# A planner's costs, one reserved ring slot and spills piece by piece in a two-layer decoder trunk

## The chip, the cores and the metric

The kernel runs on all 8 cores of one Trainium2 chip, one batch item on each core; the cores exchange nothing. The time is that of the slowest core, in microseconds (us). Of a core's engines five matter here: PE (matmul), DVE and ACT (elementwise), POOL and SP, which here do little but issue DMAs, POOL those that cast f32 to bf16, SP the others.

## The reference

Per batch item x is 2048 positions by 1024 channels. Six sublayers follow each other: FFN, mixer, FFN, FFN, S5, FFN, each wrapped in the same frame.

```python
def sublayer(x, fn, mod_k, g_pre, g_post, res_weight):
    shift, scale, gate = mod_k[:, 0, None, :], mod_k[:, 1, None, :], mod_k[:, 2, None, :]
    h = rmsnorm(x, g_pre) * (1.0 + scale) + shift
    y = rmsnorm(fn(h), g_post)
    return x + res_weight * gate * y

def swiglu(h, w_in, w_out):                  # 1024 -> 2 x 2816 -> 1024
    a, b = jnp.split(h @ w_in, 2, axis=-1)
    return (jax.nn.silu(a) * b) @ w_out

cond = jax.nn.silu(c)
for l in range(DEPTH):                       # DEPTH = 2
    mod = (cond @ ada_w[l] + ada_b[l]).reshape(-1, N_SUB, 3, D_MODEL)
    ...
```

The mixer of layer 0 joins causal pooling and chunked spatial gating. That of layer 1 (S5) is a complex diagonal state-space model over 64 groups of 16 channels, followed by a gated linear unit (GLU): `a * sigmoid(b)` of `gelu(y) @ w_glu`.

## The kernel before, in words

**Halves and sublayers.** The 2048 positions are split into two halves, p = 0 and 1, of 1024. Channels lie on partitions, in 8 blocks of 128. Sublayers are numbered s = 0 to 5; s = 4 is S5. `win(s, p, feed, lo, hi)` is the FFN's first matmul for one half: for each of 22 column blocks m it loads one weight tile and does 32 matmuls of 128x512, after which ACT does the Silu and DVE the product. `wout(s, p, feed)` is the second: eight output blocks j with two weight tiles and 44 matmuls each. `pre_norm` and `post_norm` square x or y on ACT or DVE into `sqt`, sum over the channels with small matmuls `ps<-sqt,consts` on PE, and then scale on DVE and ACT, pre_norm into `HA` (half 0) or `HB` (half 1), the input of win.

**Weights and modulation.** Weights stream through `ring`, five slots (NRING) of 4 KB on each partition. `ring_load` takes the next slot in turn: bf16 weight tiles `ring<-win_r`, `wout_r`, `glu_r` are issued by POOL, f32 modulation tiles `ring<-ada_r` by SP. The modulation vector is a matrix-vector product with ada_w, done on DVE: `mod_tile` multiplies one ring tile by the condition and accumulates (`ring<-ring,cond`, line 473). `mod_feed(rate)` puts such tiles among the work, half a tile or one per m of win and per j of wout. 128 tiles go through the ring, the first 16 through `Ureg` at the start. `mod_fin` finishes a sublayer's modulation once its tiles are done.

**S5.** `s5_setup`, at the start, makes the S5 matrices with many small transposes (`ps<-consts,HB`, line 380). `s5(p)` runs in blocks: `sphase` (small matmuls 64x128), a scan, `yphase` (small matmuls 128x128). It loads its input and matrices by DMA (`xT_sb<-Ud_scr`, `HA<-Kd_scr` or `HB<-Kd_scr`, ...). Win matmuls of another half fill PE between the groups: those of win(3, 1) in s5(0), of win(5, 0) in s5(1). As S5 needs room, `spill(0)` writes half 0 of x to memory before it (`Xs_scr<-xT_sb`) and `reload(0)` reads it back. `load_g` then reads S5's output into `HA` (`HA<-Yd_scr`) for `glu`.

**What sets the order.** No engine's order is written by hand. `Prog.op` records each operation with the pieces of memory (256 bytes) that it reads and writes, a cost, and a class. `Prog.schedule` runs a list scheduler over all of them: each engine takes, of what is planned to be ready, the lowest class (small matmuls of norms, S5 and transposes -1, main matmuls and evacuations 0, the rest 1 or 2), and then the lowest index. Each engine's instructions are emitted in the order so found, with semaphore waits between engines. The costs therefore decide the order, and the order alone is what the chip runs.

Of the kernel before, what the change touches and what calls it, by code (L numbers as in the profile page):

```python
# [48 lines left out]


class View:
    def __init__(self, ap, key, n, space, f32):
        self.ap, self.key, self.n, self.space, self.f32 = ap, key, n, space, f32


class Prog:
# [65 lines left out]
    def schedule(self):  # L122
        ops = self.ops
        n = len(ops)
        succ = [[] for _ in range(n)]
        left = [0] * n
        for o in ops:
            ds = o["deps"] | o["order"]
            left[o["i"]] = len(ds)
            for d in ds:  # L130
                succ[d].append(o["i"])
        ready = [o["tgt"] for o in ops]
        free = {e: 0.0 for e in ENGS}
        future = {e: [] for e in ENGS}
        now = {e: [] for e in ENGS}
        fset = None
        dma_free = 0.0
        for o in ops:
            if left[o["i"]] == 0:
                heap_push(future[o["eng"]], (ready[o["i"]], o["i"]))  # L140
        seq = []
        while len(seq) < n:
            best, be = None, None
            for e in ENGS:
                if now[e]:
# [12 lines left out]
            start = best  # L158
            cost = o["cost"]
            if be == "act" and o["fset"] is not None and o["fset"] != fset:  # L160
                cost += 1283.0
                fset = o["fset"]
            end = start + cost
            free[be] = end
            if o["chan"] is not None:
                dma_free = max(end, dma_free) + o["nbytes"] / 260.0
                done = dma_free + 1900.0
            elif be == "pe":
                done = end + 170.0
            else:  # L170
                done = end
            o["start"], o["done"] = start, done
            seq.append(i)
            for s in succ[i]:
                lat = 0.0 if ops[s]["eng"] == be and o["chan"] is None else 70.0
                if s in ops[s]["order"] or (be == "pe" and ops[s]["eng"] == "pe"):
                    lat = end - done
                if i in ops[s]["order"] and i not in ops[s]["deps"]:
                    lat = end - done
                ready[s] = max(ready[s], done + lat)  # L180
                left[s] -= 1
# [77 lines left out]
class Sb:  # L259
# [6 lines left out]
    def view(self, off, dims, f32, p0, np_):  # L266
        sz = 4 if f32 else 2
        if off % sz:
            raise ValueError("alignment")
        w = self.nbytes // sz  # L270
        e = off // sz
        lo = e + sum(min(0, s * (c - 1)) for s, c in dims)
        hi = e + sum(max(0, s * (c - 1)) for s, c in dims) + 1
        if lo < 0 or hi > w:
            raise ValueError("%s: %d to %d of %d" % (self.name, lo, hi, w))
        ap = bass.AP(self.h[f32], p0 * w + e, [[w, np_]] + [list(d) for d in dims])
        n = 1
        for _, c in dims:
            n *= c
        return View(ap, (self.name, lo * sz, hi * sz), n, "sb", f32)  # L280

    def f(self, off, dims, p0=0, np_=128):
        return self.view(off, dims, True, p0, np_)
# [5 lines left out]
def build():  # L289
# [46 lines left out]
    with st:  # L336
# [31 lines left out]
        def raw(v):  # L368
            return v.ap if isinstance(v, View) else v
# [4 lines left out]

        def mm(o, l, r, start=True, stop=True, cls=0):
            P.op("pe", lambda e: e.matmul(o.ap, l.ap, r.ap, start=start, stop=stop), reads=keys(l, r), writes=keys(o),  # L376
                 cost=max(60.0, r.n / 2.4 + 3.0) * (4 if r.f32 else 1), cls=cls)

        def tr(o, i, ident, cls=-1):
            P.op("pe", lambda e: e.transpose(o.ap, i.ap, ident.ap), reads=keys(i, ident), writes=keys(o), cost=120.0, cls=cls)  # L380
# [1 line left out]
        def act(o, i, func, bias=0.0, scale=1.0, cls=1):  # L382
            r, w = rw([o], [i, bias, scale])
            c = 186.0 + 0.833 * i.n + (93.0 if isinstance(bias, View) else 0) + (93.0 if isinstance(scale, View) else 0)
            P.op("act", lambda e: e.activation(out=o.ap, in_=i.ap, func=func, bias=raw(bias), scale=raw(scale)),  # L385
                 reads=r, writes=w, cost=c, cls=cls, fset=TABLE_SET.get(func))

        def tt(o, a, b, op, cls=1):
            r, w = rw([o], [a, b])
            P.op("dve", lambda e: e.tensor_tensor(out=o.ap, in0=a.ap, in1=b.ap, op=op), reads=r, writes=w,  # L390
                 cost=(a.n + 151) / 0.96, cls=cls)

        def stt(o, a, s, b, op0, op1, cls=1):
            r, w = rw([o], [a, s, b])
# [18 lines left out]
        def dma(q, o, i, chan, batch, nbytes, reads=(), writes=(), cls=1, tgt=0.0):  # L413
            P.op(q, lambda e: e.dma_start(out=raw(o), in_=raw(i)), reads=list(reads) + keys(i), writes=list(writes) + keys(o),  # L414
                 chan=chan, batch=batch, cost=530.0 if q == "pool" else 60.0, nbytes=nbytes, cls=cls, tgt=tgt)

        c_off = [0]

# [28 lines left out]
        def bat():  # L447
            batch_n[0] += 1
            return batch_n[0]

        def ring_load(src, n, f32=False):
            s = ring_n[0] % NRING
            ring_n[0] += 1
            v = (RING.f if f32 else RING.b)(s * 4096, [[1, n]])
            dma("sp" if f32 else "pool", v, src, ("ring", s, f32), bat(), 128 * n * 4)
            return s
# [114 lines left out]
        def evac(bank, j, nn):  # L571
            act(y_at(j, nn), PS(bank), AF.Copy, cls=0)
            q = sq_slot()
            tt(q, PS(bank), y_at(j, nn), ALU.mult, cls=0)
            mm(PS(4 + nn), ones, q, start=(j == 0), stop=(j == 7), cls=-1)
# [12 lines left out]
                    tt(u_at(m, nn), PS(pb), u_at(m, nn), ALU.mult, cls=0)  # L588
                mod_feed(feed)

        def wout(s, p, feed):
            l, sub, _ = ORDER[s]
            f = 0 if sub == 0 else 1
            for j in range(8):
                base = (j % 2) * 2
                for half in range(2):
                    slot = ring_load(d_wout[l, f, j, :, half * 1408:(half + 1) * 1408], 1408)
                    for nn in range(2):
                        for kk in range(11):
                            m = half * 11 + kk  # L600
                            mm(PS(base + nn), rb(slot, kk * 128), u_at(m, nn), start=(m == 0), stop=(m == NM - 1))
                for nn in range(2):
                    evac(base + nn, j, nn)
                mod_feed(feed)

        PI = float(np.pi)
# [273 lines left out]
        def spill(p):  # L880
            b = bat()
            for k in range(8):
                dma("sp", Xs[p][k * 128:(k + 1) * 128, :], X.f(p * 32768 + k * 4096, [[1, 1024]]), "spill", b, 524288,
                    writes=[("Xs", (p * 8 + k) * GRAN, (p * 8 + k + 1) * GRAN)])

        def reload(p):
            for k in range(8):
                dma("sp", X.f(p * 32768 + k * 4096, [[1, 1024]]), Xs[p][k * 128:(k + 1) * 128, :], ("rel", k), bat(), 524288,
                    reads=[("Xs", (p * 8 + k) * GRAN, (p * 8 + k + 1) * GRAN)])

        def s5(p):
# [107 lines left out]
        def glu(yb):  # L999
            for j2 in range(8):  # L1000
                slot = ring_load(d_glu[j2], 2048)
                for nn in range(2):
# [49 lines left out]
        pre_norm(3, 1)  # L1052
        wout(3, 0, 0.0)
        post_norm(3, 0)
        spill(0)
        pre_norm(4, 0)
        win(3, 1, 1.0, 0, 9)
        ssm_in(0)
        s5(0)
        win(3, 1, 1.0, 9, NM)  # L1060
# [1 line left out]
        post_norm(3, 1)  # L1062
        pre_norm(4, 1)
        load_g(0)
        reload(0)
        glu(U)
        ssm_in(1)
        post_norm(4, 0, perm=True, yb=U)
        spill(0)
# [4 lines left out]
        glu(X)  # L1074
        post_norm(4, 1, perm=True, yb=X)
        pre_norm(5, 1, yb=X)
        reload(0)
        wout(5, 0, 0.0)
        win(5, 1, 0.0)
        post_norm(5, 0, store=True)  # L1080
        wout(5, 1, 0.0)
# [71 lines left out]
```

How the kernel before makes its waits and increments, by code:

```python
                def body(eng):  # L233
                    for o in ops:
                        if o["eng"] != e:
                            continue
                        for key, val in waits[o["i"]]:
                            if key[0] == "chan":
                                eng.wait_ge(csem[key[1]], val)
                            else:
                                eng.wait_ge(esem[key[1]], self.ops[val]["cnt"])
                        inst = o["fn"](eng)
                        if o["chan"] is not None:
                            inst.then_inc(csem[o["chan"]], 16)
                        elif o["sig"]:
                            inst.then_inc(esem[e], 1)
                    if e == final_wait_eng:
                        for c, v in total.items():
                            eng.wait_ge(csem[c], v)
```

## Time and profile before

| | |
|---|---|
| time, median of 3 runs | 2733.66 us (2732.17 to 2739.25) |
| profiled execution, its own time | 2747.23 us |
| its span on the slowest core (core 4) | 2745.6 us |
| spans of the 8 cores | 2715.9 to 2745.6 us |
| mean granted clock of the cores | 0.945 to 0.955 of full speed |
| PE, DVE, ACT busy | 88%, 48%, 35% |

Busy shares are means over stages that differ much. The gaps of PE (the span less its busy time) are read stretch by stretch: a view of waits says for each engine, in a stretch, what it waited for in the end, how long in total, how many times, and the longest. All times within a run count from the start of the span.

### The profile page before, as it was taken

How to read it: one execution, taken by the hardware profiler on the slowest of the kernel's cores; microseconds unless marked ns; L12 is line 12 of the kernel's file. 1: busy time of each engine (PE TensorE's matmuls, PEld its weight loads, DVE VectorE, ACT ScalarE, POOL GpSimd, SP SyncE). 2: the span in 40 equal slices, each digit the busy share in tenths (PEclk: the TensorE clock that was granted, in tenths of full speed). 3: DMA queues.
4: the chain of work that ended last, by engine and by line, in shares of the span. 5: the costliest groups of instructions: out<-in, count | busy, mean ns of one | idle time of the engine just before them, and what ended most of it. 6: DMA issues, size and time to landing. Idle time of an engine off the chain costs nothing.

```text
span 2745.6 us, 34226 instructions; the slowest of 8 cores (2715.9 to 2745.6 us)
## 1 busy us (share of the span) xinstructions
PE 2417.5 (88%) x11061; PEld 1056.5 (38%) x11281; DVE 1325.9 (48%) x2491; ACT 966.2 (35%) x1429; POOL 185.1 (7%) x354
## 2 busy tenths in 40 slices
PE   1789999996787999999999969779998888989995
PEld 0344444442233444444444424333443333334442
DVE  3496236437876631372246162566265662434213
ACT  2435123315336331251225152353376453342111
POOL 0000000000000001000000000000000000000000
PEclk9999999997888999999999989989999899999997
DMA  9464566661222664665566446646647454347443
GB/s 266 106 139 101 121 142 141 134 129 31 47 47 54 145 142 75 138 144 108 103 144 140 75 127 156 143 86 132 122 80 191 88 89 96 58 115 143 77 64 82
DMA packets 149885, 310.43 MB, mean 113 GB/s; under 512 B 64448, under 2 KB 64832, under 8 KB 149712
## 3 DMA queue, kind: packets, MB, share of 16 engines
q0 software_dynamic: 50400, 161.67, 36.0%
q1 hardware_dynamic: 99312, 146.58, 17.3%
q8 instruction: 94, 1.54, 0.2%
q14 instruction: 79, 0.65, 0.1%
HBM read 439.64 MB, written 30.20 MB: 171 GB/s over the span
## 4 chain that ended last, share of the span: by engine, by line
PE 70%; DVE 12%; issue 5%; ACT 5%; DMA 4%; SPq 4%; DVEq 0%; ACTq 0%; POOLq 0%
PE ps L376 70%; SPq L414 4%; DVE xT_sb L390 3%; ACT xT_sb L385 2%; DVE HB L390 2%; DVE Yreg L395 1%; DVE Ureg L390 1%; DVE Yreg L390 1%; DMA ring<-win_r 1%; DVE Ureg L395 1%; ACT L385 1%; DMA Ureg<-ada_r 1%; DMA HA<-Kd_scr 1%; ACT HA L385 1%; DVE consts L791 1%
## 5 line engine op out<-in xcount | busy, mean ns | idle before, releaser
L376 PE MATMUL ps<-HA,ring 128*128 128x512 bf16 x3506 | 822.0, 388 | 41.8 <-ACT HA L385 20.0
L376 PE MATMUL ps<-HB,ring 128*128 128x512 bf16 x3003 | 695.5, 388 | 28.2 <-DMA ring<-win_r 24.1
L376 PE MATMUL ps<-Ureg,ring 128*128 128x512 bf16 x3006 | 701.0, 384 | 5.6 <-ACT Ureg L385 1.8
L376 PEld LDWEIGHTS ps<-HA,ring 128*128 128x128 bf16 x3584 | 351.9, 99 | 468.1 <-issue 89.1
L390 DVE TENSOR_TENSOR Ureg<-ps,Ureg 128x512 bf16<-128x512 f32 (+1 forms) x384 | 264.7, 690 | 537.0 <-PE ps L376 472.7
L385 ACT ACTIVATE Ureg<-ps 128x512 bf16<-128x512 f32 (+1 forms) x416 | 246.6, 596 | 738.9 <-PE ps L376 682.4
L376 PEld LDWEIGHTS ps<-HB,ring 128*128 128x128 bf16 x3072 | 303.7, 99 | 396.2 <-issue 60.2
L376 PEld LDWEIGHTS ps<-Ureg,ring 128*128 128x128 bf16 x3072 | 301.2, 99 | 353.1 <-issue 15.3
L390 DVE TENSOR_TENSOR sqt<-ps,Yreg 128x512 bf16<-128x512 f32 x160 | 110.2, 691 | 503.5 <-ACT Yreg L385 498.8
L385 ACT ACTIVATE Yreg<-ps 128x512 f32<-128x512 f32 (+1 forms) x192 | 113.8, 596 | 590.1 <-PE ps L376 544.6
L376 PE MATMUL ps<-sqt,consts 128*128 128x512 bf16 x379 | 154.1, 409 | 107.6 <-ACT sqt L385 92.1
L473 DVE SCALAR_TENSOR_TENSOR ring<-ring,cond 128x1024 f32<-128x1024 f32 x128 | 156.3, 1221 | 83.5 <-DMA ring<-ada_r 71.0
L414 POOL DMA_DIRECT2D ring<-win_r x176 | 92.9, 528 | 1425.8 <-DVE ring L473 665.4
L385 ACT ACT_TABLE_LOAD x116 | 148.8, 1283 | 113.0 <-PE ps L376 103.8
L385 ACT ACTIVATE sqt<-xT_sb 128x512 bf16<-128x512 f32 x208 | 127.5, 627 | 152.9 <-DVE xT_sb L390 81.6
L390 DVE TENSOR_TENSOR Yreg<-xT_sb,rstd 128x512 f32<-128x512 f32 x176 | 110.5, 685 | 61.4 <-ACT rstd L385 58.6
L390 DVE TENSOR_TENSOR xT_sb<-xT_sb 128x512 f32<-128x512 f32 (+9 forms) x264 | 122.5, 464 | 30.0 <-ACT xT_sb L385 6.2
L395 DVE SCALAR_TENSOR_TENSOR Yreg<-Yreg,consts,rstd 128x512 f32<-128x512 f32 x160 | 119.3, 745 | 20.0 <-ACT rstd L385 19.7
L376 PEld LDWEIGHTS ps<-sqt,consts 128*128 128x128 bf16 x384 | 37.5, 98 | 227.6 <-issue 218.4
L390 DVE TENSOR_TENSOR xT_sb<-xT_sb,Yreg 128x512 f32<-128x512 f32 x160 | 110.4, 690 | 13.2 <-DVE Yreg L395 1.0
L414 POOL DMA_DIRECT2D ring<-wout_r x128 | 67.5, 528 | 695.9 <-PE ps L376 584.8
L385 ACT ACTIVATE xT_sb<-ps 128x256 f32<-128x256 f32 (+2 forms) x112 | 67.4, 602 | 61.7 <-PE ps L376 54.7
(86 smaller groups left out, 923.3 us busy)
## 6 DMA issues: line engine op xcount, KB each, us to landing
ring<-win_r POOLq DMA_DIRECT2D x176, 512.0 KB, 6.5
ring<-ada_r SPq DMA_DIRECT2D x128, 512.0 KB, 4.8
ring<-wout_r POOLq DMA_DIRECT2D x128, 352.0 KB, 4.5
xT_sb<-xT SPq DMA_DIRECT2D x32, 256.0 KB, 9.9
Ureg<-ada_r SPq DMA_DIRECT2D x16, 512.0 KB, 18.3
Xs_scr<-xT_sb SPq DMA_DIRECT2D x16, 512.0 KB, 6.1
xT_sb<-Xs_scr SPq DMA_DIRECT2D x16, 512.0 KB, 6.4
ring<-glu_r POOLq DMA_DIRECT2D x16, 512.0 KB, 5.2
```

The costliest lines, as they stand in the source:

```text
L376: P.op("pe", lambda e: e.matmul(o.ap, l.ap, r.ap, start=start, stop=stop), reads=keys(l, r), writes=keys(o), cost=max(60.0, r.n / 2.4 + 3. ...
L385: P.op("act", lambda e: e.activation(out=o.ap, in_=i.ap, func=func, bias=raw(bias), scale=raw(scale)), reads=r, writes=w, cost=c, cls=cls, ...
L390: P.op("dve", lambda e: e.tensor_tensor(out=o.ap, in0=a.ap, in1=b.ap, op=op), reads=r, writes=w, cost=(a.n + 151) / 0.96, cls=cls)
L395: P.op("dve", lambda e: e.scalar_tensor_tensor(out=o.ap, in0=a.ap, scalar=raw(s), in1=b.ap, op0=op0, op1=op1), reads=r, writes=w, cost=(a. ...
L414: P.op(q, lambda e: e.dma_start(out=raw(o), in_=raw(i)), reads=list(reads) + keys(i), writes=list(writes) + keys(o), chan=chan, batch=batc ...
L473: P.op("dve", lambda e: e.scalar_tensor_tensor(out=slot_view.ap, in0=slot_view.ap, scalar=1.0, in1=COND.b(0, [[1, 1024]]).ap, op0=ALU.mult ...
L791: P.op("dve", lambda e, v=v, bn=bn: e.bn_stats(out=bn.ap, in_=v.ap), reads=keys(v), writes=keys(bn), cost=250.0)
```

## The change

1. **The planner's numbers.** A small matmul (class below 0) whose input comes from another engine is planned as ready 700 ns later (SLACK). DMAs are planned at 240 instead of 260 bytes per ns, and with 2600 instead of 1900 ns behind. Matmuls cost at least 0.8 ns a column of the stationary operand instead of 60 ns. ACT and DVE operations with a far stride (32 bytes or more) are planned longer.
2. **Ring slots.** f32 modulation tiles always take slot 4; weight tiles turn over slots 0 to 3.
3. **Spills and reloads.** `spill(0)` ahead of pre_norm(4, 0) becomes eight pieces, one behind each of m = 0 to 7 of win(3, 1). The two `reload(0)` become pieces behind the squares of glu and behind the evacuations of wout(5, 0).

The number of operations stays the same. Lines of mod_tile and the others shift by a few.

```diff
+SLACK = 700.0
...
-                dma_free = max(end, dma_free) + o["nbytes"] / 260.0
-                done = dma_free + 1900.0
+                dma_free = max(end, dma_free) + o["nbytes"] / 240.0
+                done = dma_free + 2600.0
...
+                if ops[s]["eng"] == "pe" and be != "pe" and ops[s]["cls"] < 0:
+                    lat += SLACK
...
-                 cost=max(60.0, r.n / 2.4 + 3.0) * (4 if r.f32 else 1), cls=cls)
+                 cost=max(0.8 * l.n, r.n / 2.4 + 2.2) * (4 if r.f32 else 1), cls=cls)
...
+            if i.far or o.far:
+                c += 0.85 * i.n
...
         def ring_load(src, n, f32=False):
-            s = ring_n[0] % NRING
-            ring_n[0] += 1
+            if f32:
+                s = NRING - 1
+            else:
+                s = ring_n[0] % (NRING - 1)
+                ring_n[0] += 1
...
-        spill(0)
         pre_norm(4, 0)
-        win(3, 1, 1.0, 0, 9)
+        for m in range(9):
+            win(3, 1, 0.0, m, m + 1)
+            if m < 8:
+                spill(0, [m], [len(P.ops) - 1])
+            mod_feed(1.0)
...
-        reload(0)
-        glu(U)
+        glu(U, lambda j, a: reload(0, [j], a))
...
-        reload(0)
-        wout(5, 0, 0.0)
+        wout(5, 0, 0.0, lambda j, a: reload(0, [j], a))
```

What this does to the order is shown at three places. The first is PE from the middle of post_norm(3, 0) and pre_norm(4, 0), whose small matmuls are `ps<-sqt,consts`, on to the first part of win(3, 1), `ps<-HB,ring`. Before:

```order
L376 MATMUL ps<-HB,ring 128x512 x6
L376 MATMUL ps<-sqt,consts 128x512
L376 MATMUL ps<-HB,ring 128x512 x9
L376 MATMUL ps<-sqt,consts 128x512
L376 MATMUL ps<-HB,ring 128x512 x16
L376 MATMUL ps<-sqt,consts 128x512
L376 MATMUL ps<-HB,ring 128x512 x5
L376 MATMUL ps<-sqt,consts 128x512 x7
L376 MATMUL ps<-HB,ring 128x512 x192
```

Of the change, the same place:

```order
L379 MATMUL ps<-HB,ring 128x512 x23
L379 MATMUL ps<-sqt,consts 128x512
L379 MATMUL ps<-HB,ring 128x512 x5
L379 MATMUL ps<-sqt,consts 128x512
L379 MATMUL ps<-HB,ring 128x512 x2
L379 MATMUL ps<-sqt,consts 128x512
L379 MATMUL ps<-HB,ring 128x512 x5
L379 MATMUL ps<-sqt,consts 128x512
L379 MATMUL ps<-HB,ring 128x512 x2
L379 MATMUL ps<-sqt,consts 128x512
L379 MATMUL ps<-HB,ring 128x512 x6
L379 MATMUL ps<-sqt,consts 128x512
```

The seven square matmuls that stood in a row now stand one by one with 2 to 6 matmuls of win(3, 1) between them; after two more rows of this kind follow 153 of win(3, 1).

The second place is PE in s5(1), at the end of its second block: `ps<-xT_sb,HB 128x128` is yphase, `64x128` the next sphase, and `ps<-HA,ring` are filling matmuls of win(5, 0). Before:

```order
L376 MATMUL ps<-HA,ring 128x512 x4
L376 MATMUL ps<-xT_sb,HB 128x128 x20
L376 MATMUL ps<-HA,ring 128x512 x10
L376 MATMUL ps<-xT_sb,HB 128x128 x12
L376 MATMUL ps<-HA,ring 128x512 x14
L376 MATMUL ps<-xT_sb,HB 128x128 x12
L376 MATMUL ps<-HA,ring 128x512 x20
L376 MATMUL ps<-xT_sb,HB 64x128 x16
```

Of the change:

```order
L379 MATMUL ps<-HA,ring 128x512 x8
L379 MATMUL ps<-xT_sb,HB 128x128 x20
L379 MATMUL ps<-HA,ring 128x512 x13
L379 MATMUL ps<-xT_sb,HB 128x128 x12
L379 MATMUL ps<-HA,ring 128x512 x11
L379 MATMUL ps<-xT_sb,HB 128x128 x12
L379 MATMUL ps<-HA,ring 128x512 x35
L379 MATMUL ps<-xT_sb,HB 64x128 x16
```

More filling matmuls stand ahead of the dependent groups: 8 for 4, 13 for 10, 35 for 20.

The third place is PE at the end of s5(1), from its last small group over the rest of win(5, 0) into the first of glu's tiles, whose squares are `ps<-sqt,consts`. Before:

```order
L376 MATMUL ps<-xT_sb,HB 128x128 x2
L376 MATMUL ps<-HA,ring 128x512 x4
L376 MATMUL ps<-xT_sb,HB 128x128 x20
L376 MATMUL ps<-HA,ring 128x512 x10
L376 MATMUL ps<-xT_sb,HB 128x128 x24
L376 MATMUL ps<-HA,ring 128x512 x97
L376 MATMUL ps<-sqt,consts 128x512
```

Of the change:

```order
L379 MATMUL ps<-xT_sb,HB 128x128 x2
L379 MATMUL ps<-HA,ring 128x512 x8
L379 MATMUL ps<-xT_sb,HB 128x128 x20
L379 MATMUL ps<-HA,ring 128x512 x13
L379 MATMUL ps<-xT_sb,HB 128x128 x12
L379 MATMUL ps<-HA,ring 128x512 x11
L379 MATMUL ps<-xT_sb,HB 128x128 x12
L379 MATMUL ps<-HA,ring 128x512 x62
L379 MATMUL ps<-sqt,consts 128x512
```

Behind the last small group stand 62 matmuls instead of 97. The last 39 of the 97, and 42 of the 62, are glu's; the rest are win(5, 0)'s.

## Rows read from the trace of the kernel before

**Rows 1.** The page: span, busy time, one group, one kind of DMA issue.
```profile
span 2745.6 us, 34226 instructions; the slowest of 8 cores (2715.9 to 2745.6 us)
...
PE 2417.5 (88%) x11061; PEld 1056.5 (38%) x11281; DVE 1325.9 (48%) x2491; ACT 966.2 (35%) x1429; POOL 185.1 (7%) x354
...
L473 DVE SCALAR_TENSOR_TENSOR ring<-ring,cond 128x1024 f32<-128x1024 f32 x128 | 156.3, 1221 | 83.5 <-DMA ring<-ada_r 71.0
...
ring<-ada_r SPq DMA_DIRECT2D x128, 512.0 KB, 4.8
```

**Rows 2.** Windows: busy us (and count) of PE, PEld, DVE, ACT, POOL; clock.
```profile
1600.00:1650.00 50.00, 22.71 (x91) 8.82 (x91) 38.02 (x62) 31.64 (x46) 2.64 (x5) 0.72 0.47 142
1700.00:1950.00 250.00, 213.80 (x1063) 94.09 (x1082) 126.01 (x293) 85.37 (x115) 14.78 (x28) 0.89 0.62 132
...
375.00:500.00 125.00, 124.33 (x558) 55.76 (x568) 73.34 (x118) 37.18 (x58) 8.96 (x17) 0.98 0.64 143
```

**Rows 3.** Chain that ended last, 1590 to 1660: start, us, what.
```profile
1594.35 10.89 PE ps L376 x49
...
1646.98 11.61 PE ps L376 x40
```

**Rows 4.** Waits, 1600 to 1650: us in total, times, longest.
```profile
POOL ring L414 <- DVE ring L473: 48.4, 4, 45.9
...
PE ps L376 <- DMA ring<-win_r: 21.8, 1, 21.8
...
PE ps L376 <- ACT sqt L385: 5.2, 6, 1.2
```

**Rows 5.** Timeline, 1615 to 1665: start, us, engine, instruction, idle before.
```profile
1628.02 10.67 ACT L385 ACTIVATE HA<-Yreg,consts 128x512 bf16<-128x512 f32 x15
...
1638.86 1.23 DVE L473 SCALAR_TENSOR_TENSOR ring<-ring,cond 128x1024 f32<-128x1024 f32 x1 [5.43 <-ACT HA L385]
1640.01 0.08 DVE L473 DVE_READ_ACCUMULATOR ring<-ring,cond 128x1 f32 x1
...
1640.64 0.53 POOL L414 DMA_DIRECT2D ring<-win_r  x1 [45.92 <-DVE ring L473]
```

**Rows 6.** Timeline of SP, 1560 to 1660: start of a run of issues, length.
```profile
1578.56 30.99 SPq L414 DMA_DIRECT2D ring<-ada_r  x4
```

**Rows 7.** Waits of PE, 150 to 250.
```profile
PE ps L380 <- DVE HB L390: 9.0, 13, 1.3
```

**Rows 8.** Waits of PE, 1700 to 1950.
```profile
PE ps L376 <- DMA HA<-Kd_scr: 11.6, 3, 9.8
PE ps L376 <- DMA xT_sb<-Ud_scr: 10.6, 2, 6.4
PE ps L376 <- ACT xT_sb L385: 9.9, 12, 2.5
```

**Rows 9.** Waits of PE, 2100 to 2350.
```profile
PE ps L376 <- ACT xT_sb L385: 11.9, 15, 2.9
PE ps L376 <- DMA HB<-Kd_scr: 9.4, 3, 3.3
PE ps L376 <- DMA xT_sb<-Ud_scr: 6.2, 2, 3.1
```

**Rows 10.** Waits of PE, 370 to 376.
```profile
PE ps L376 <- DMA ring<-win_r: 2.2, 1, 2.2
```

**Rows 11.** Timeline near the start, 81 to 90.
```profile
86.09 0.17 DVE L390 TENSOR_TENSOR consts<-consts 128x16 f32<-128x16 f32 x1 [4.47 <-DMA consts<-lnb_r]
```

**Rows 12.** DMA issues, 375 to 500 and 1125 to 1270: median us to landing.
```profile
ring<-ada_r SPq DMA_DIRECT2D x17, 512.0 KB, 5.9
...
ring<-ada_r SPq DMA_DIRECT2D x19, 512.0 KB, 4.9
```

**Rows 13.** DMA issues, 1151 to 1152 and 1158 to 1159.
```profile
ring<-ada_r SPq DMA_DIRECT2D x1, 512.0 KB, 7.4
...
ring<-ada_r SPq DMA_DIRECT2D x1, 512.0 KB, 4.7
```

More of the change, by code:

```diff
@@ L51, with __init__ @@
 class View:
-    def __init__(self, ap, key, n, space, f32):
-        self.ap, self.key, self.n, self.space, self.f32 = ap, key, n, space, f32
+    def __init__(self, ap, key, n, space, f32, far=False):
+        self.ap, self.key, self.n, self.space, self.f32, self.far = ap, key, n, space, f32, far
 class Prog:
@@ L279, in view @@
             n *= c
-        return View(ap, (self.name, lo * sz, hi * sz), n, "sb", f32)
+        return View(ap, (self.name, lo * sz, hi * sz), n, "sb", f32, abs(dims[-1][0]) * sz >= 32)
     def f(self, off, dims, p0=0, np_=128):
@@ L390, in tt @@
             P.op("dve", lambda e: e.tensor_tensor(out=o.ap, in0=a.ap, in1=b.ap, op=op), reads=r, writes=w,
-                 cost=(a.n + 151) / 0.96, cls=cls)
+                 cost=(a.n * (1.75 if o.far else 1.0) + 151) / 0.96, cls=cls)
         def stt(o, a, s, b, op0, op1, cls=1):
@@ L411, in ms, with dma @@
             P.op("dve", lambda e: e.memset(o.ap, val), writes=keys(o), cost=(o.n + 100) / 0.96, cls=cls)
-        def dma(q, o, i, chan, batch, nbytes, reads=(), writes=(), cls=1, tgt=0.0):
+        def dma(q, o, i, chan, batch, nbytes, reads=(), writes=(), cls=1, tgt=0.0, after=()):
             P.op(q, lambda e: e.dma_start(out=raw(o), in_=raw(i)), reads=list(reads) + keys(i), writes=list(writes) + keys(o),
-                 chan=chan, batch=batch, cost=530.0 if q == "pool" else 60.0, nbytes=nbytes, cls=cls, tgt=tgt)
+                 chan=chan, batch=batch, cost=530.0 if q == "pool" else 60.0, nbytes=nbytes, cls=cls, tgt=tgt, after=after)
         c_off = [0]
@@ L589, in win, with wout @@
                 mod_feed(feed)
-        def wout(s, p, feed):
+        def wout(s, p, feed, each=None):
             l, sub, _ = ORDER[s]
@@ L603, in wout @@
                     evac(base + nn, j, nn)
+                if each is not None:
+                    each(j, [len(P.ops) - 2])
                 mod_feed(feed)
@@ L878, in ssm_in, with spill, reload @@
                     writes=[("Ud%d" % p, mt * GRAN, (mt + 1) * GRAN)])
[L880 to L883, printed above, removed]
+        spill_b = [None]
+        def spill(p, ks=range(8), after=()):
+            if ks[0] == 0:
+                spill_b[0] = bat()
+            b = spill_b[0]
+            for k in ks:
+                dma("sp", Xs[p][k * 128:(k + 1) * 128, :], X.f(p * 32768 + k * 4096, [[1, 1024]]), "spill", b, 524288, after=after,
                     writes=[("Xs", (p * 8 + k) * GRAN, (p * 8 + k + 1) * GRAN)])
-        def reload(p):
-            for k in range(8):
-                dma("sp", X.f(p * 32768 + k * 4096, [[1, 1024]]), Xs[p][k * 128:(k + 1) * 128, :], ("rel", k), bat(), 524288,
+        def reload(p, ks=range(8), after=()):
+            for k in ks:
+                dma("sp", X.f(p * 32768 + k * 4096, [[1, 1024]]), Xs[p][k * 128:(k + 1) * 128, :], ("rel", k), bat(), 524288, after=after,
                     reads=[("Xs", (p * 8 + k) * GRAN, (p * 8 + k + 1) * GRAN)])
@@ L997, in load_g, with glu @@
                     reads=[("Yd%d" % p, k * GRAN, (k + 1) * GRAN)])
-        def glu(yb):
+        def glu(yb, each=None):
             for j2 in range(8):
@@ L1011, in glu @@
                     act(q, y, AF.Square, cls=0)
+                    if each is not None and nn == 1:
+                        each(j2, [len(P.ops) - 1])
                     mm(PS(4 + nn), ones, q, start=(j2 == 0), stop=(j2 == 7), cls=-1)
```

## The prediction

> **What bounds the kernel now.** I read the page first, then the windows and PE's waits stretch by stretch, then the chain, the timeline and the DMA issues where a wait was large. PE is busy 2417.5 us of a 2745.6 us span, DVE 48% and ACT 35% of it [rows 1]. So the time is the matmul stream plus PE's gaps, some 328 us. In a dense win stage there is nothing to win: PE is busy 124.33 of 125 us, and 49 matmuls take 10.89 us, 0.222 us each [rows 2, 3]. The 32 matmuls of one win m therefore take 7.1 us. The gaps lie elsewhere: start-up, the mixer, the S5 blocks, and one stall near 1647 us. The change adds and removes no instruction, so each term below is a gap that grows or shrinks.
>
> **A. The stall at 1647 us.** In 1600 to 1650 PE works 22.71 of 50 us, at a granted clock of 0.72 [rows 2]. The waits there name one chain: PE waits 21.8 us for a weight tile, and POOL waited 45.9 us for DVE before it could issue that tile [rows 4]. The timeline says why [rows 5]: ACT writes HA from 1628.02 to 1638.69, and only then, at 1638.86 and after 5.43 us of waiting, comes DVE's product of the first mod tile. SP had issued four mod tiles from 1578.56 on [rows 6], and one more beside the spill. So all five ring slots held mod tiles, each waiting for DVE, and DVE queued them behind pre_norm(4, 0). POOL, queued behind them, gets its slot at 1640.64, and PE restarts at 1646.98 [rows 3, 5].
> After the change no mod tile can take a weight slot: weights turn over slots 0 to 3, mod tiles use slot 4 alone. Four tiles of win(3, 1) can be loaded while DVE and ACT prepare HA. The order of PE also shows the small square matmuls, in before seven in a row just ahead of the 192, spread among win's matmuls. The 21.8 us and the 5.2 us of waits on squares [rows 4] should both go. After the restart 40 matmuls took 11.61 us [rows 3], where 40 x 0.222 = 8.9 would do: 2.7 us of slow clock, which fall away if PE does not stop. 21.8 + 5.2 + 2.7 = 29.7: **-30**, and at the least -21.8. Late next here are the mod tiles themselves, each one cycle (I, below) after the other; mod_fin of sublayer 5, which needs them, must be done only at pre_norm(5, 0), near 2040 us.
>
> **B. s5_setup, 150 to 250 us.** PE waits 9.0 us in 13 pieces for DVE HB, each behind a small transpose [rows 7]. With 700 ns added to its readiness such a transpose is placed some three matmuls later (0.7 us). The mean wait is 0.69 us: **-7** of 9.
>
> **C. The first S5 block, 1700 to 1950 us.** PE waits 11.6 us for HA<-Kd_scr (3, the longest 9.8), 10.6 us for xT_sb<-Ud_scr, 9.9 us for ACT in 12 pieces [rows 8]; it is busy 213.80 of 250 [rows 2]. The order of the two blocks changes alike, as shown for the second: between dependent groups of small matmuls stand 8 and 13 win matmuls instead of 4 and 10, so 3 to 4 more, 0.7 to 0.9 us each. That covers nearly all of the ACT pieces (0.8 us in the mean, say -7). The groups that wait for DMA stand up to 7 matmuls (1.6 us) later in this block; over its five DMA waits that is at most -8, and the one of 9.8 us is only shortened: -5. **-12**; bounds 0 (the gaps only move, since the filler is the same 13 win tiles) and -20.
>
> **D. The second block, 2100 to 2350 us.** 11.9 us for ACT in 15 pieces, 9.4 for HB<-Kd_scr, 6.2 for Ud_scr [rows 9]. Here the step ahead of the last sphase group grows from 20 to 35 matmuls, 3.3 us, which is as long as the longest Kd_scr wait. I take the ACT pieces at -9 and the DMA waits of Kd_scr and Ud_scr, 15.6 us, at -11. But filler spent earlier is missing at the end: behind the last group of small matmuls stand 97 matmuls to the first square in before and 62 in after; without glu's own (39 and 42, read off the same place) 58 and 20 are cover for the load of HA, a DMA that depends on that group. 38 x 0.222 = 8.4 us less cover come back as wait. -20 + 8 = **-12**; bounds 0 and -20.
>
> **E to H.** E: the single ring wait of 2.2 us at 371 us [rows 10] comes from the shared ring: **-2**. F: in pre_norm(5, 0) nine squares stand without win matmuls between them instead of five; six such waits took 5.2 us, 0.87 each [rows 4], so four more are **+3** (0 to +6). G: start-up. The second mod tile of the ring moves ahead of mod_fin on SP and DVE, where DVE waits 4.47 us for consts<-lnb_r anyway [rows 11]; behind it a few serial mod tiles lie amid the first evacuations: **+2** (0 to +5). H: the mixer's blocks stand in the same order: **0**. The spill pieces in win(3, 1) and the reload pieces in glu and wout cost 0: they are the same 24 SP issues, and the work that hides them is a whole stage, with their readers behind it; uncovered, one would cost a landing, which for a 512 KB ring tile is 4.8 us [rows 1].
>
> **I. One slot for mod tiles.** This is the edit's price. A tile's cycle in a single slot is serial: product and accumulator read, 1.23 + 0.08 = 1.3 us, then the issue (0 to 0.55 us: POOL's at 1640.64 follows the read, done at 1640.09, by 0.55) [rows 5], then the landing. In before up to five slots hid the landing. DVE takes its queue in order, so if the cycle is longer than the 7.1 us of a win m, evacuations queue behind the product and PE stops with them. Break-even is a landing of 7.1 - 1.3 - 0.55 = 5.25 us, or 5.8 if the issue is instant. The medians in two win stages are 5.9 and 4.9 [rows 12], and single issues alternate between 7.4, issued with a weight tile, and 4.7, alone [rows 13]. I take 5.5: 0.25 x 61 such gaps in win(0, 1), win(2, 0) and win(2, 1) = 15 us, less some 10 us of slack, as each stage starts ahead: **+5** (0 to +40). A fault of one stage alone, win(0, 1) at 5.9: 0.65 x 19 = 12 us.
> The Trainium skill, page "DMA: Bandwidth & Descriptors", section "Rules for kernel authors", says: issue the DMA early and wait on its semaphore late, so that its fixed cost overlaps. It speaks against this part of the change: mod tiles in one slot can be issued only after the last was consumed. By the same page ("Anatomy of one DMA") a 512 KB tile on an idle path would take 2.0 + 1.2 = 3.2 us, an estimate by which the cycle is 5.1 us and hidden, I would be 0 and the time 2676. The trace's 4.7 to 7.4 us under load are what I use, and by them the cycle is at the limit.
>
> **Sum**, against the profiled execution's own time of 2747.2 us: -30 - 7 - 12 - 12 - 2 + 3 + 2 + 5 = -53, so 2694. The median of the three runs, 2733.7, lies 13.5 below that execution; the same step gives **2681 us**.
>
> **The rivals.**
> 1. **Mod chain paces the win stages.** At a mean landing of 6.05 us, the mean of 4.7 and 7.4: 0.8 x 61 - 10 = +39 instead of +5, time 2715; between 2700 and 2728. For it: the alternation in rows 13, and that the 5.9 median is of a stage with one tile for each m. Against: page median 4.8 of 128 [rows 1]. Chance 0.22.
> 2. **Slower: every mod tile is issued beside a weight tile.** PE's progress releases both, so they may lock in step, with 7.4 us each: (7.4 - 5.25) x 61 - 10 = +121, time 2681 - 5 + 121 = 2797. It decides (slower than before by more than 8 us) from a landing of about 6.5 us: 58 us of gain without I, 10 of slack and 8 make 76, over 61 gaps 1.25 us above 5.25. For it, rows 13; against it, that a late mod tile shifts its own next issue away from the weight's. Chance 0.08.
> 3. **S5 waits only move.** C and D at 0 because the loads end when they end, and mod tiles ahead of S5's loads on SP hold up those loads by up to 10 us in all: time 2681 + 24 = 2705, at worst 2715. Chance 0.13.
> 4. **The change does not do what it says**: HA's own lateness at 1638.86 holds PE even when the ring is full of weights. Then win(3, 1), which reads HB, would have to be starved otherwise; the order shows nothing of the kind. -30 would be -5 and the time 2706 or, with rival 1, about 2735. Chance 0.04.
>
> **How the numbers follow.** The forecast, in 2662 to 2700, has 0.53. Range 2655 to 2728: it holds the forecast, rival 3 and nearly all of rival 1; left out are rival 2, part of 4 and the ends. A measurement of this kernel tells some 0.3% (8 us) from no change. Faster: 0.53 + 0.22 + 0.13 = 0.88; within 0.3%: the rest of rival 4 and a mild rival 2, 0.04; slower 0.08.
>
> **What would show it.** A: no PE gap over 3 us between 1600 and 1660, a clock near 0.95 there, POOL's win_r issues ahead of the HA writes. B: waits on DVE HB under 3 us. C and D: PE busy over 225 of each 250 us, and a wait on HA<-Yd_scr at the end of the second block of about 10 us. I: in win(0, 1), win(2, 0), win(2, 1) PE busy still over 0.98; if it is lower, DVE's waits at the products for DMA ring<-ada_r, 71.0 us now [rows 1], grow well over that, and landing medians are over 5.3 us. Wrong I am above all if a mod tile lands in over 5.8 us in the mean.

## The result and the profile after

The changed kernel takes 2652.12 us in the median of 4 runs, that before 2736.45 of 4; the ratio is 0.9673, with a 95% interval of 0.9637 to 0.9708, so 80 to 99 us less. The prediction was 2681 us, 2655 to 2728. The direction was right, the gain more than half as large again as forecast (84 us between the medians, for 53), and the time 3 us below the range. One of the four executions of the changed kernel, 3058.90 us, fell in a slower state at a lower clock, which such a program shows in some executions whatever the kernel; ratios leave such executions out, and the median of the other three is 2645.72 us.

The page of the changed kernel: span, busy time, one group and one kind of DMA issue:

```profile
span 2642.7 us, 34457 instructions; the slowest of 8 cores (2625.2 to 2642.7 us)
...
PE 2378.3 (90%) x11281; PEld 1058.5 (40%) x11281; DVE 1323.4 (50%) x2491; ACT 949.4 (36%) x1419; POOL 185.9 (7%) x354
...
L481 DVE SCALAR_TENSOR_TENSOR ring<-ring,cond 128x1024 f32<-128x1024 f32 x128 | 156.1, 1220 | 75.5 <-DMA ring<-ada_r 73.4
...
ring<-ada_r SPq DMA_DIRECT2D x128, 512.0 KB, 4.8
```

Against [rows 1] DVE does the same work; its wait for modulation tiles went from 71.0 to 73.4 us and their median landing stayed at 4.8. The two profiled executions differ by 103 us, the medians over the eight cores by 94. PE's busy time fell from 2417.5 us [rows 1] to 2378.3, though it does the same matmuls (11281 weight loads in both): so 39 of the 103 us are not gaps. Busy time per stretch after, columns as in [rows 2]:

```profile
360.00:485.00 125.00, 125.00 (x581) 56.69 (x580) 67.12 (x108) 40.97 (x63) 9.01 (x17) 1.00 0.67 149
...
1567.00:1617.00 50.00, 50.00 (x233) 22.65 (x232) 40.08 (x62) 42.34 (x61) 3.71 (x7) 1.00 0.63 126
1612.10:1889.80 277.70, 257.39 (x1327) 115.33 (x1326) 144.73 (x326) 99.51 (x138) 19.09 (x36) 0.96 0.69 142
1993.70:2276.60 282.90, 253.48 (x1298) 111.67 (x1299) 144.59 (x331) 127.34 (x172) 15.37 (x29) 0.95 0.52 104
```

The last two are S5(0), to the end of wout(3, 1), and win(5, 0) with the second glu. The same two before:

```profile
1670.30:1973.60 303.30, 266.85 (x1303) 117.72 (x1327) 136.89 (x311) 94.48 (x131) 19.53 (x37) 0.91 0.63 132
2077.80:2379.00 301.20, 262.07 (x1270) 113.37 (x1296) 143.61 (x327) 136.55 (x178) 15.30 (x29) 0.92 0.49 95
```

The stretch of the stall, 22.71 us of PE work in 50 [rows 2], is now 50.00 of 50 at a clock of 1.00, not 0.72. The dense stage gained a little: 568 weight loads in 125 us before, 580 now (the matmul count of before, 558, lacks some records). There the slow clock of that trace, 0.98, is enough to explain it. POOL's timeline in the stretch of the stall shows why it is gone:

```profile
1582.77 0.53 POOL L419 DMA_DIRECT2D ring<-win_r  x1 [7.18 <-PE ps L379]
1590.75 0.53 POOL L419 DMA_DIRECT2D ring<-win_r  x1 [7.46 <-PE ps L379]
```

POOL issues a tile every 7 to 8 us and waits for PE alone, where it had waited 45.9 us for DVE [rows 4].

For a map I took, in the trace of each kernel, the start of the weight load of every main matmul and cut the time at the last one of each stage, in us; medians over the eight cores, so columns need not sum. Left out are the start before the first of them, wout(5, 0), win(5, 1) and the end; "all" is the whole span. "Wouts" are the six that hold no S5 work and no pre_norm of S5's end, "wins" are win(0, 1), (2, 0), (2, 1) and (3, 0), "stall" is m = 0 to 5 of win(3, 1), "S5(0)" runs on to the end of wout(3, 1), and "glu(0)" to the end of ssm_in(1). The two rows in brackets cut the same time another way. The columns are the experiments below.

```
stretch          before change     e1     e2     e3     e4     e7     e9    e10    e11
setup, win(0,0)   193.1  191.1  192.2  194.0  191.5  192.8  193.4  191.2  192.8  194.6
6 wouts           484.6  474.0  474.0  491.6  486.1  474.0  474.0  474.0  484.7  477.0
4 wins            626.8  623.1  624.5  623.1  623.2  623.2  623.1  623.1  624.1  623.1
mixer             272.8  268.3  271.4  270.2  268.1  270.4  268.8  267.6  270.0  268.2
stall              76.1   45.3   75.9   45.5   45.2   75.7   45.3   45.3   75.8   45.3
S5(0)             299.5  273.7  299.6  289.8  279.4  279.3  276.4  286.3  285.1  270.8
glu(0)             99.9   92.0  100.3  100.0   94.6   91.9  107.4   92.1  100.0   99.7
S5(1)             235.5  222.1  226.2  236.2  218.1  220.0  223.7  225.6  220.3  220.5
glu(1)             69.0   69.9   68.6   68.2   70.2   70.0   70.7   66.3   70.9   72.9
[to win(5,0)]     104.2  103.9  103.8  104.3  102.4  103.8  107.4  103.9  104.2  103.2
[to wout(5,0)]    299.6  280.9  290.9  299.9  281.0  278.0  294.6  282.2  285.8  289.6
all              2728.9 2634.7 2708.1 2695.9 2653.0 2674.6 2661.0 2646.8 2697.6 2651.2
```

**A gain that is only the cut.** By the row glu(0) the change gains 8 us there. But the end of its last main matmul is not the start of the next. In the change nine squares of pre_norm(5, 0) stand behind that matmul in a row, where five stood before, and PE waits for them: 12.0 us pass before the first matmul of win(5, 0), 4.5 before the change, in the median of the cores. The rows in brackets, cut at that first matmul and at the first of wout(5, 0), give 104.2 and 103.9 us, no gain, and then 18.7 us for win(5, 0) and glu(1) together.

**The busy time shrank too.** Where PE no longer waits it also works faster. For each stretch I split the difference into PE's idle and busy time, and estimated what the slow clock cost as the share not granted times PE's busy time under it (us, medians over the cores; the third row is cut as in the second bracket):

```
stretch             time    idle    busy   slow clock in it
stall              -30.8   -26.7    -4.3    -3.4
S5(0)              -25.8   -17.4    -9.0    -7.6
win(5,0), glu(1)   -18.7    -9.5   -10.6    -9.9
6 wouts            -10.6    -1.4    -9.2     0.0
all                -94.2   -52.4   -41.6   -22.6
```

How the clock falls can be seen before, in the wait of 9.8 us for `HA<-Kd_scr` [rows 8], which runs from 1725.80 to 1735.65. From 1715 to 1727 the granted clock was 1.00, and then

```profile
1728.00:1741.00 13.00, 5.35 (x28) 2.37 (x29) 0.69 (x1) 1.01 (x2) 0.00 (x0) 0.50 0.76 192
```

that is, the lower of its two levels. The nine filling matmuls behind the wait took 4.05 us, 0.45 each, for 0.22 at the full clock.

**What the waits had not told.** The six wouts gain 10.6 us, although a PE wait is hardly listed there. PE's weight loads show it. Their timeline in wout(2, 0) before, with one row of DVE's (start, us, instruction, idle before):

```profile
1042.96 0.69 DVE L390 TENSOR_TENSOR sqt<-ps,Yreg 128x512 bf16<-128x512 f32 x1 [7.11 <-ACT Yreg L385]
1043.76 0.10 PEld L376 LDWEIGHTS ps<-sqt,consts 128*128 128x128 bf16 x1 [0.42 <-issue]
1043.80 2.25 PEld L376 LDWEIGHTS ps<-Ureg,ring 128*128 128x128 bf16 x11
1046.47 0.10 PEld L376 LDWEIGHTS ps<-sqt,consts 128*128 128x128 bf16 x1 [0.43 <-issue]
```

And after:

```profile
1029.10 0.10 PEld L379 LDWEIGHTS ps<-sqt,consts 128*128 128x128 bf16 x1
1029.31 0.74 PEld L379 LDWEIGHTS ps<-Ureg,ring 128*128 128x128 bf16 x4
```

Before, each square stood where its input was just being finished: DVE wrote that of the first from 1042.96 to 1043.65, and its weight load started only at 1043.76. So it is for all 15 squares in this stretch: the load starts 0.11 to 0.12 us after DVE is done. After, DVE is done 0.58 us or more before each load, and none stands apart. The waits of that wout sum it up, before:

```profile
PEld ps L376 <- issue: 6.9, 15, 1.0
```

After, that view of the same wout is empty. A weight load normally starts 0.12 us after the last one's end, so 15 pieces of 6.9 us in all are some 5 us late; part is caught up behind, and 81 us became 79, 0.15 us a square. The matmul rows hide this, since their ends are modelled.

### The profile page after: what moved, and what is told of

Read it like the earlier page. It is cut to its first block, busy times and chain, and to the rows that moved or that the text cites. A ratio compares the mean times of both kernels' runs of the same rounds, so it can differ in the third digit from the quotient of the medians.

```text
span 2642.7 us, 34457 instructions; the slowest of 8 cores (2625.2 to 2642.7 us)
## 1 busy us (share of the span) xinstructions
PE 2378.3 (90%) x11281; PEld 1058.5 (40%) x11281; DVE 1323.4 (50%) x2491; ACT 949.4 (36%) x1419; POOL 185.9 (7%) x354
## 4 chain that ended last, share of the span: by engine, by line
PE 75%; DVE 12%; SPq 4%; issue 3%; DMA 3%; ACT 2%; DVEq 0%; ACTq 0%
PE ps L379 75%; SPq L419 4%; DVE xT_sb L395 2%; DVE HB L395 2%; DVE Ureg L395 1%; DVE Yreg L400 1%; DVE Yreg L395 1%; DVE Ureg L400 1%; DMA HB<-Kd_scr 1%; DVE consts L801 1%; DMA ring<-ada_r 0%; DMA Ud_scr<-Yreg 0%; DVE xT_sb L400 0%; DVE consts L802 0%; DMA HA<-Kd_scr 0%
## 5 line engine op out<-in xcount | busy, mean ns | idle before, releaser
L379 PE MATMUL ps<-HB,ring 128*128 128x512 bf16 x3072 | 686.0, 382 | 0.8 <-ACT Yreg L390 0.6
L481 DVE SCALAR_TENSOR_TENSOR ring<-ring,cond 128x1024 f32<-128x1024 f32 x128 | 156.1, 1220 | 75.5 <-DMA ring<-ada_r 73.4
## 6 DMA issues: line engine op xcount, KB each, us to landing
xT_sb<-xT SPq DMA_DIRECT2D x32, 256.0 KB, 10.5
```

The source lines that it names most:

```text
L481: P.op("dve", lambda e: e.scalar_tensor_tensor(out=slot_view.ap, in0=slot_view.ap, scalar=1.0, in1=COND.b(0, [[1, 1024]]).ap, op0=ALU.mult ...
```

## The experiments

Each is an edit of the kernel before or of the changed one. They leave nothing of the computation out. Stage times are those of the map; "above the change" is the difference of the ratios, in us.

**e1: slack alone**, on the kernel before.

```diff
+SLACK = 700.0
...
+                if ops[s]["eng"] == "pe" and be != "pe" and ops[s]["cls"] < 0:
+                    lat += SLACK
```

> The kernel before with SLACK = 700 alone. Theory (the planner's deferral of small matmuls gives the gain outside the stall): the spaced weight loads ahead of each square in wout vanish (2.4 us in each of 8 wouts, -19), the setup gives -3, the two S5 blocks most of their -44; the stall at 1647 us stays. Together -50 to -65, about 2680, ratio near 0.98. Rival (the S5 gain comes from the DMA figures or the far costs, the slack gives only the wouts): -20 to -25, about 2713, ratio 0.992.

Ratio 0.9913 (0.9884 to 0.9942), -24 us. The wouts went to 474.0 as in the change, and S5(1) gained 9.3 us, but S5(0) nothing (299.6): there PE's waits for ACT and for `xT_sb<-Ud_scr` fell by 9 us and those for `HA<-Kd_scr` rose by 10 (13.1 to 22.8, medians over the cores). The stall stayed at 75.9. The rival's size came out: slack is the wouts and some of S5(1).

**e2: reserved slot alone**, on the kernel before (the `ring_load` hunk of the change).

> The kernel before with the reserved slot 4 for modulation tiles alone. Theory: the stall of 21.8 us and what lies around it go, and the wait of 2.2 us at 371 us: -32 to -36, about 2702, ratio 0.987 to 0.988, and the win stages keep PE over 0.98 busy. Rival (one slot paces the win stages, the gain in the dense stages of the change came in spite of it): win(0, 1), win(2, 0), win(2, 1) longer by 5 to 15 us in all, ratio 0.991 to 0.994. Second rival (the stall moves to another engine): ratio over 0.995.

Ratio 0.9861 (0.9842 to 0.9881), -38 us. Stall stretch 76.1 to 45.5, -30.6, and S5(0) -9.7. The four wins take 623.1 us, as in e4, where modulation tiles have five slots: one slot does not pace them, though DVE waited 151.4 us for modulation tiles in this run, for 71.0 [rows 1]. The first theory held, with a little more than its -32 to -36; both rivals fell.

**e3: the change without slack** (`SLACK = 0.0`).

> The changed kernel with SLACK = 0. Theory: the wouts go back to 81.3 us each (+19), the S5 blocks lose most of their gain (+25 to +35); the stall stays away. 45 to 55 us above the change, about 2700, ratio to before 0.987. Rival (S5's gain is from the DMA figures): +20 to +25, about 2675, ratio 0.977.

Ratio 0.9752 (0.9722 to 0.9782), 22 us above the change. Wouts back at 486.1; S5(0) 5.7 us longer, win(5, 0) and glu(1) not longer (281.0 for 280.9). So most of S5's gain is not from slack, against the theory, but the rival's reason (the DMA figures) was still to be tested.

**e4: the change with the shared ring** (`s = ring_n[0] % NRING` for all tiles).

> The changed kernel with modulation and weight tiles sharing five slots in turn, as before. Theory: PE's stall near 1600 us comes back, since the order on DVE again puts the five products behind the whole of pre_norm(4, 0): +30 to +36 above the change, about 2686, ratio 0.980. Rival (the spread of the spill or the planner's numbers removed the stall, not the slot): within 5 us of the change, ratio 0.968.

Ratio 0.9781 (0.9762 to 0.98), 30 us above the change. The stall is back in its old form, the waits of its trace in 1550 to 1660:

```profile
POOL ring L419 <- DVE ring L478: 73.7, 6, 45.7
...
PE ps L379 <- DMA ring<-win_r: 21.8, 1, 21.8
```

These are the 45.9 and 21.8 us of [rows 4], to 0.2 us, with the spill already spread. With e2 this shows that the slot alone decides the stall.

**e5, e6, e7: three more parts undone, one by one.** e5 plans DMAs as before:

```diff
-                dma_free = max(end, dma_free) + o["nbytes"] / 240.0
-                done = dma_free + 2600.0
+                dma_free = max(end, dma_free) + o["nbytes"] / 260.0
+                done = dma_free + 1900.0
```

> The changed kernel with DMA planned as before (260 bytes per ns, 1900 ns behind). Theory (the planner now expects S5's loads later and puts more filling matmuls ahead of their readers): the two S5 stretches lose most of what slack does not explain, +20 to +30 in all, about 2675, ratio 0.976. Rival (the figures hardly change the order; the spread of spills and reloads frees SP and the DMA engines): within 5 us of the change, ratio 0.967.

e6 puts `spill(0)` back ahead of pre_norm(4, 0) and both `reload(0)` in one piece.

> The changed kernel with spill and reload in one piece at their old places. Theory of the DMA figures: glu(0) loses some 5 us, the S5 blocks 0 to 5: ratio 0.969. Rival (the spread is what gives S5's gain and that of glu(0)): +20 to +35, ratio 0.976 to 0.980.

e7 undoes the costs of matmuls and of far operations:

```diff
-                 cost=max(0.8 * l.n, r.n / 2.4 + 2.2) * (4 if r.f32 else 1), cls=cls)
+                 cost=max(60.0, r.n / 2.4 + 3.0) * (4 if r.f32 else 1), cls=cls)
...
-            if i.far or o.far:
-                c += 0.85 * i.n
...
-                 cost=(a.n * (1.75 if o.far else 1.0) + 151) / 0.96, cls=cls)
+                 cost=(a.n + 151) / 0.96, cls=cls)
```

> The changed kernel with the costs of matmuls and of far ACT and DVE operations as before. Theory of the DMA figures: S5 loses 0 to 8 us, the start 0 to 2: ratio 0.968 to 0.970. Rival (the far costs, which sit on S5's ACT copies with a stride, are what spaces its groups): +15 to +30, ratio 0.973 to 0.979.

e5: 0.9683 (0.9638 to 0.9729); e6: 0.967 (0.9629 to 0.9712); both as the change: e5's theory fell, and e6's rival. So neither the DMA figures nor the spreading is worth anything that can be measured here. e7: 0.978 (0.9755 to 0.9805), 29 us above the change: its rival held in size. In the traces 13.7 us of it are win(5, 0) and glu(1), 2.7 S5(0) and 3.5 glu(0).

**e8: the DMA figures alone**, on the kernel before (the reverse of e5's diff).

> The kernel before with the new DMA figures alone (240 bytes per ns, 2600 ns behind). Theory: S5(0) and S5(1) shorter by 10 to 20 us each, the stall and the wouts unchanged: -20 to -35, about 2708, ratio 0.988 to 0.993. Rival: nothing over 5 us, ratio 0.998 to 1.002.

Ratio 0.9998 (0.998 to 1.0016): nothing, as its rival said.

**e9, e10: the ACT far cost, undone and alone.** The line is `if i.far or o.far: c += 0.85 * i.n` in `act`.

> The changed kernel with one line of costs undone: ACT operations with a far stride planned at 400 ns again, as before, instead of 617. Theory (the planner's too short ACT copy is what left PE waiting in the S5 blocks, and e7's loss is this line): +20 to +29 above the change, all of it between S5(0) and glu(1), ratio 0.975 to 0.978. Rival (e7's loss is from the cost of the small matmuls): within 6 us of the change, ratio 0.967 to 0.970.

> The kernel before with that one line alone: ACT operations with a far stride planned 0.85 ns an element longer. Theory: S5(0) and S5(1) shorter by 10 to 15 us each, the rest as before: -20 to -30, about 2712, ratio 0.989 to 0.993. Rival (it helps only together with slack): within 6 us of before, ratio over 0.998.

e10: 0.989 (0.9869 to 0.9911), -30 us on the kernel before: S5(0) -14.4, win(5, 0) and glu(1) -13.8, the rest nearly unchanged. About half of each is idle time (-7.0 and -7.4), half slow clock (-7.2 and -7.5). e9: 0.9708 (0.9689 to 0.9728), 10 us above the change, though the two intervals just overlap; in the trace S5(0) is 12.6 us longer. e10's theory held; of e9's the place held in part (S5(0) alone), the size did not. The trace of the kernel before says what the line corrects (busy us, mean ns of one):

```profile
L385 ACT ACTIVATE xT_sb<-ps 128x256 f32<-128x256 f32 x64 | 38.8, 607 | 18.1 <-PE ps L376 12.3 <-ACT xT_sb L385 0.7
L385 ACT ACTIVATE xT_sb<-xT_sb 128x1016 bf16<-128x1016 f32 x16 | 30.8, 1928 | 19.3 <-DVE xT_sb L390 18.7
```

The planner of before took 399 and 1032 ns for these two copies of S5, that of the change 617 and 1896. It thought them done early, and put their readers on PE close behind the group before: eight of the twelve that waited in [rows 8] have one to five fillers ahead. (The other four, 14 to 99 fillers behind, hold 5.8 of the 9.9 us.) PE's waits for ACT xT_sb in 1700 to 1950 were 9.9 us in 12 pieces [rows 8]; in e10's trace, over its 1690 to 1940, they are

```profile
PE ps L376 <- ACT xT_sb L387: 2.4, 3, 1.7
```

The Trainium skill ("SBUF — State Buffer", section "Specifications (TRN2)") says that SBUF has lines of 16 bytes and that each step to a new line costs extra. These copies step 64 bytes on their SBUF side; 1928 ns for 1016 elements against 627 for 512 dense ones agrees.

**e11, e12: three parts.** The kernel before with slot, slack and the ACT far cost; e12 with a slack of 1400.

> The kernel before with three parts of the change: reserved slot, slack of 700 ns, and the ACT far cost; DMA figures, matmul costs, DVE far cost and the spreading of spills stay as before. Theory: these three are the whole gain: 2645 to 2660, ratio 0.966 to 0.971. Rival (the parts that alone did nothing matter together): over 2668, ratio over 0.974.

> The three parts with a slack of 1400 instead of 700 ns. Theory: the wouts do not gain (their squares are already ready in time), S5's groups stand some 3 matmuls deeper and its remaining waits, mostly for DMA, shrink by 0 to 10 us; less cover before glu(1) gives back 0 to 5: ratio 0.964 to 0.970. Rival (deferral that is not needed costs as much as it gains or more): ratio over 0.971.

e11: 0.9723 (0.97 to 0.9746), 14 us above the change; e12: 0.9687 (0.9669 to 0.9705). Three parts give most of the gain (76 of 89 us). Whether they give all is open: the ratio lies between those of the theory and of the rival, the intervals of e11 and the change just overlap, and the traces differ by 16.5 us, 8.7 of them in win(5, 0) and glu(1).

**e13, e14, e15: matmul cost undone; slack of 350 and of 1400 in the change.**

> The changed kernel with matmuls planned as before (60 ns for a small one instead of 102). Theory: this line orders pre_norm(4, 1)'s squares in glu(0), worth the 8 us by which the change and e5, e6, e9 are shorter there than before and e11, and does little in S5: +5 to +12 above the change, ratio 0.969 to 0.972. Rival: it is half of e7's loss in the S5 blocks too: +15 or more, ratio over 0.973.

> The changed kernel with a slack of 350 ns. Theory (a square is ready about 0.1 us too late for its weight load in wout, which costs 0.3 to 0.4 us each; any slack above that removes it): wouts at 79.0 us as with 700, S5 within 8 us: ratio 0.966 to 0.971. Rival (the whole 0.4 us of the spaced weight load is missing readiness, so 350 is short of it): wouts at 80 to 81 us, +8 to +16, ratio over 0.971.

> The whole change with a slack of 1400 ns. Theory (e12 against e11: S5's two stretches 18 us shorter, the mixer 9 longer): 5 to 15 us below the change, ratio 0.961 to 0.966. Rival (that was luck of one order): within 5 us of the change, or slower.

e13: 0.9644 (0.9621 to 0.9667); e14: 0.9649 (0.963 to 0.9668); e15: 0.9648 (0.9631 to 0.9665). All three are the change within the intervals. The matmul cost is worth nothing alone, and that theory fell; the 8 us that it was to explain are those of the cut. With 350 ns the six wouts take 475.6 us, so 350 ns are nearly enough. With 1400 ns S5(0) is 4 us shorter and win(5, 0) with glu(1) 5, but the mixer 6 longer and the whole the same: the theory that deferral goes on paying fell too.

## Why the prediction was off, point by point

**A, the stall: right.** -30 forecast, -30.8 measured (e2 alone -30.6, e4 the reverse +30). It is the slot and nothing else.

**The step that failed stands ahead of the sum:** "So the time is the matmul stream plus PE's gaps", of which every term is "a gap that grows or shrinks". The matmul stream was taken as fixed, but PE's busy time fell by 41.6 us of the 94.2. The waits alone came out at -52.4 us, for some -50 forecast (the sum without A's 2.7 us of clock). That this total fits is partly luck: B's 7 us did not come, C gave more than its -12 and D less. Missing are two parts of the busy time:

- **The slow clock, -22.6 us.** A prices it, with 2.7 us (3.4 measured). C and D take away waits of the same kind and do not, though [rows 2] have 0.89 there. It was 7.6 us in S5(0) and 9.9 in win(5, 0) and glu(1).
- **The late weight loads, some 9 us of the 10.6 in the six wouts.** "In a dense win stage there is nothing to win" was carried over to every stretch without a listed PE wait. It stood in the trace, in the weight loads; I read PE's waits and busy time only, where busy was 99%. No term of the sum covers it. e1 and e3 show that slack gives the wouts.

The four wins were 3.7 us shorter as well, but that is no gain of the change. They take 623 to 625 us in the trace of every other run, in e8's too, which is as slow as before; only the trace of the kernel before has 626.8, with 2.7 us of slow clock and E's wait in them.

**C was mis-sized by half**, and its bound was wrong. S5(0) gave 25.8 us where C said -12 and -20 at most; that bound and the missing terms set the range's low end, which the time undercut by 3 us. Of the 25.8 us 17.4 are waits and most of the rest the clock. Its reason was wrong too: I put it down to slack, which alone gives S5(0) nothing (299.6 in e1), as rival 3 would have it. The ACT far cost alone gives -14.4, the slot alone -9.7, which add up to -24.1; undoing one at a time costs 12.6 and 5.6, and undoing slack 5.7. No run has those two alone together. Why the slot helps S5(0) I can only argue: POOL's weight tiles no longer take turns with modulation tiles there. What e2's trace shows is that PE's wait for `xT_sb<-Ud_scr` fell from 9.0 to 1.7 us, in the median of the cores.

**D was mis-sized too:** win(5, 0) and glu(1) gave 18.7 us, not 12. (Cut at the ends of stages, S5(1) -13.4 and glu(1) +0.9 seem to make it right; that counts to glu(0) a gain of 8 us which is only the longer wait behind the cut.) The waits gave 9.5 us, a little less than forecast, the clock the rest. PE's waits in 1950 to 2280 after:

```profile
PE ps L379 <- DMA HB<-Kd_scr: 13.3, 3, 4.8
PE ps L379 <- DMA HA<-Yd_scr: 9.2, 1, 9.2
...
PE ps L379 <- ACT xT_sb L390: 3.1, 2, 1.7
```

The one wait of 9.2 us is the lost cover before glu's load, forecast as about 10; waits for ACT xT_sb fell from 11.9 to 3.1 [rows 9], the -9 forecast. Of the -11 for DMA waits little came: those for Kd_scr rose from 9.4 to 13.3, those for Ud_scr fell from 6.2 to 0.6. And the give-back was not 8 us: HA<-Yd_scr had cost 5.4 before.

**B was wrong.** The waits of the setup, 9.0 us in 13 pieces [rows 7], stayed:

```profile
PE ps L383 <- DVE HB L395: 9.4, 14, 1.1
```

The whole stretch gained 1.9 us, not 7, and it varies between 191 and 195 us over the runs. The transposes did not move as forecast. They come as one and then seven; in 150 to 250 the first one stands straight behind 28 small matmuls in nearly every group, before and after, and ahead of the seven stand 2 to 13 win matmuls before, 4 to 11 after.

**I, the single slot, +5 forecast: 0 measured.** The four wins take 623.1 us with one slot and 623.2 with five (e4). The landings that I feared in the mean did not come; medians in the wins after, in 370 to 485 and 1100 to 1253:

```profile
ring<-ada_r SPq DMA_DIRECT2D x17, 512.0 KB, 5.1
...
ring<-ada_r SPq DMA_DIRECT2D x21, 512.0 KB, 5.0
```

Both lie below the break-even of 5.25, where the 5.9 of [rows 12] lay above. Rivals 1 and 2 fell, and rivals 3 and 4 with C, D and A. The rule on early issue that the prediction takes from the Trainium skill ("DMA: Bandwidth & Descriptors", section "Rules for kernel authors") had no price here: 623.1 us with the late issue, 623.2 without. The page's 3.2 us of landing would have made I 0 too, but no window here shows it: the medians are 5.0 and 5.1 (its section is about DMAs that GpSimd issues, and SP issues these). My reading is that a late issue costs nothing as long as the cycle fits the stage's period.

**E, F, G, H.** E: the 2.2 us went. F: the nine squares in a row are there, and PE's waits for ACT sqt between S5(0) and win(5, 0) went from 5.0 to 6.8 us in the median of the cores, +1.8 for +3. wout(5, 0) takes 104.5 us for 102.4, which no term has. G: the start takes 86.0 us instead of 86.6, +2 forecast. H: the mixer is 4.5 us shorter, 0 forecast; in e3 268.1 us, in e1 271.4, so not by slack; no single part gives it, and 2.5 of it are there in e8's trace too, which gains nothing. The far cost of DVE was not tried by itself. So it stays open why undoing three costs together loses 29 us (e7), where two of them alone lose 10 (e9) and nothing (e13).

Term by term, medians over the cores: stall -31, S5(0) -26, win(5, 0) and glu(1) -19, six wouts -11, mixer -4, four wins -4, setup and win(0, 0) -2, glu(0) 0, the rest +2.

## What to carry to other kernels

A planner that orders instructions is worth correcting where its costs are wrong by half on an operation that another engine waits for; changing the figures of DMA rate and matmul cost alone did nothing that could be measured here. Buffers shared in turn by two streams let the slower consumer block the faster stream: one slot of its own for the slow stream ended a 30 us stall, and its single buffering was free since product, issue and landing fit the stage's 7 us. Price a wait of PE with the clock that it costs behind it: in S5 that came to half as much as the wait itself, or as much. Where a stage looks full by PE's busy share, compare its matmuls per us with the best stretch and look at the weight loads before writing that it has nothing to give. And cut a map of stages at the start of the next one as well as at the end of the last: a gap between them can look like a gain.

## What the runs showed of the hardware

A small matmul whose input comes late holds up its weight load too, though its weights are constants that were long there: the load came 0.11 to 0.12 us after DVE had written the input, and 0.37 to 0.51 us (once 0.98) after the last load's end, for 0.12 otherwise. The Trainium skill ("TensorE: Matmul & The Clock Gate", section "Architectural detail: the array is 16× 32×32, not 1× 128×128") says that PE's queue can pull weight loads ahead of matmuls in flight; the trace agrees for the others (a load at 1029.10 for a matmul at 1029.31), and at the late square the load came no earlier than its input. A slack of 350 ns in the plan removed nearly all of it (475.6 us for the six wouts, 474.0 with 700 ns).

The granted clock fell to half in a wait of 9.8 us and stayed there some 13 us, in which a 128x512 matmul took 0.45 us for 0.22. In S5(0), and in win(5, 0) with glu(1), the slow clock cost an estimated 14.5 and 20.4 us before, 6.9 and 10.5 after.

ACT's copies with a far stride took 607 ns for 256 elements and 1928 for 1016, where 512 dense ones took 627 (SBUF to SBUF).
